# A hybrid decoder step on eight cores: the weight stream interleaved by half groups, and the delta rule in two halves

### What is the reference?

```python
xn = rmsnorm(x, norm_mix)
xl, gl, q, k, v, z, b_raw, a_raw, u_pool, g_lru, g_dn, g_pool = split_cols(xn @ w_in)
# 1. RG-LRU: causal conv of xl, gates r and i by 64x64 blocks, a scan over time
h, h_last = rg_lru(xl, lru_gate_a_w, ..., h0);  o_lru = h * gelu(gl)
# 2. gated DeltaNet: conv + silu of q, k, v; l2norm of q, k; chunked delta rule
o, s_last = gated_delta_rule(qh, kh, vh, beta, g, s0)   # a unit lower triangle per chunk and head is solved
o_dn = rmsnorm(o) * dn_norm_w * silu(z)
# 3. pooling over windows of 2, 4, 8, 16 tokens, then a 256x256 product per group
merged = sigmoid(g_lru)*(o_lru @ w_br_lru) + sigmoid(g_dn)*(o_dn @ w_br_dn) + sigmoid(g_pool)*(o_pool @ w_br_pool)
x = x + merged @ w_out
x = x + square(relu(rmsnorm(x, norm_mlp) @ w_up)) @ w_down
y = rmsnorm(x, norm_final)          # and the states of all three branches are returned
```

### Which lines change?

It does six things at once.

1. The order of the stream: the groups are cut into halves (one tile each), and 5, then 4, then 2 panel tiles stand behind each half. TensorE's program is written as "go on in the stream to place x, then do this small product".
2. The ring has 8 slots from the start; ten more join it one by one, the first at tile 31.
3. The delta rule goes in two halves of four heads, the first at tiles 68 to 75, the second at 89 to 94.
4. The rows that the 16-row elimination needs are spread by a shuffle on VectorE instead of by products with selectors on TensorE; the eight sample triangles are two more blocks of the same elimination.
5. The gates of the LRU are four products with 64x64 weights in the four quadrants of the array, instead of two with 128x128 blocks that are half zeros.
6. The small products of the sample request use 32-row quadrants; keys and queries of a head lie side by side, so that a head's Gram products are two instead of five.

```diff
-RING = 6
+RING = 8
-ORDER = [step for i in range(12) for step in (("p", i), ("t", i))] + [("t", i) for i in range(12, UP)]
+PACE = [5] * 8 + [4] * 8 + [2] * 8
+def stream_order():
+    panels = [("t", i, t) for i in range(UP) for t in range(blocks_of("t", i))]
+    order = []
+    for n, light in enumerate(PACE):
+        order.append(("p", n // 2, n % 2))
+        order += panels[:light]
+        del panels[:light]
+    order += panels
...
-FIRST_OF = {RING + n: GROUP_END[8] + 12 + n for n in range(STEP_SLOTS)}
-FIRST_OF.update({RING + STEP_SLOTS + n: GROUP_END[9] + 11 + n for n in range(OUT_SLOTS)})
-FIRST_OF[CONV_SLOT], FIRST_OF[LRU_SLOT] = GROUP_END[11] + 17, PANEL_END[13] + 15
-FIRST_OF[K_SLOT], FIRST_OF[FRONT_SLOT] = PANEL_END[9] + 17, PANEL_END[7] + 9
+FIRST_OF = {EARLY_SLOT: 31, POOL_SLOT: 104, HEAD_SLOT: 112, HEAD_SLOT2: 113, HEAD_SLOT3: 114, K_SLOT: 118,
+            FRONT_SLOT: 119, CONV_SLOT: 128, GATE_SLOT: 134, LRU_SLOT: 136}
...
 # VectorE: the elimination
+            def row_of(j):
+                n = 15 - j
+                return dve.stream_shuffle(ROWS[j % 2][:, 0:GB * n].rearrange("p (g x) -> p g x", x=n),
+                                          g3(D16[:], 16)[:, :, j + 1:16], [j] * 16 + [16 + j] * 16)
             def eliminate(j):
-                link(tt(t, x[:, :, j:j + 1].to_broadcast([P, HC, n]), rows, ALU.mult))
+                link(tt(t, x[:, :, j:j + 1].to_broadcast([P, GB, n]), rows, ALU.mult))
+                if j < 14:
+                    row_of(j + 1)
                 link(tt(x[:, :, j + 1:16], x[:, :, j + 1:16], t, ALU.subtract))
...
 # TensorE
-                for c in range(2):
-                    mm(ax(0, c * P, P), kn(h, c * P, P), kn(h, c * P, P))
-                mm(ax(0, 256, DT, 0, DT), kn(h, SEQ, DT), kn(h, SEQ, DT))
-                mm(ax(0, 264, OWN), kn(h, P, P), QN[:, h * NT:h * NT + OWN])
-                mm(ax(0, 264 + OWN, DT, 0, DT), kn(h, SEQ, DT), QN[:, h * NT + OWN:(h + 1) * NT])...
+                mm(ax(0, 0, P), kn(h, 0, P), kn(h, 0, P))
+                mm(ax(0, P, KS - P), kn(h, P, P), kn(h, P, KS - P)).then_inc(gram_psum, 1)
...
+            def dn_step(half, s):
+                for hh in range(4):
+                    h, c = 4 * half + hh, int(s > 1)
+                    o, part = ax(0, hh * P, P), slice(hh * P, (hh + 1) * P)
...
-                mm(ax(3, 0, NC), GWT[:, t * P:(t + 1) * P], XLC[j % 2][:, m * NC:(m + 1) * NC]).then_inc(gate_psum, 1)
+                mm(ax(2, 0, NC, 0, 64), w[0:64, 0, 0:64], x[0:64, :])
+                mm(ax(2, 0, NC, 64, P), w[0:64, 1, 0:64], x[0:64, :])
+                mm(ax(3, 0, NC, 64, P), w[64:P, 0, 64:P], x[64:P, :])
+                mm(ax(3, 0, NC, 0, 64), w[64:P, 1, 64:P], x[64:P, :]).then_inc(gate_psum, 1)
...
+            to(51)
+            gram(7)
+            to(52)
+            sample_grams()
+            to(56)
+            merge_a()          # waits for the end of the elimination
+            to(57)
+            merge_a2()
+            to(58.5)
+            merge_v()
+            to(59)
+            merge_d()
+            to(60)
+            merge_v2()
+            to(61)
+            v_t(0, USE_V0)
+            merge_d2()
...
+            to(68.5)
+            dn_step(0, 0)
...
+            to(85)
+            pool_d()
+            to(86)
+            pool_y()
...
+            to(89)
+            dn_step(1, 0)
...
+            to(96)
+            gates(0, 0)
```

More of the change, by code:

```diff
@@ new lines, in blocks_of @@
+def blocks_of(kind, i):
+    return (KW if kind == "d" or BR <= i < OUT else KD) // 2
+def stream_order():
[6 more added lines that the diff above has]
+    order += panels
+    for j in range(NPANEL + 1):
+        order += [("t", UP + j, t) for t in range(8)] if j < NPANEL else []
+        order += [("d", (j - 1, d), t) for d in range(2) for t in range(4)] if j else []
+    return order
@@ L317, in load_x @@
                 sp.dma_start(XRAW[:, lo * N:hi * N], A["x"][:, lo * N:hi * N]).then_inc(x_loaded[i], 16)
[L319 to L325, removed]
+            load_x(0)
+            sp.dma_start(ring[0][:, 0:PANEL], A["w"][0][:, 0:PANEL]).then_inc(head_loaded, 16)
+            load_x(1)
+            sp.dma_start(ring[0][:, PANEL:TILE], A["w"][0][:, PANEL:TILE]).then_inc(ring_full[0], 16)
+            load_x(2)
+            load_x(3)
+            for i in range(1, NTILES):
                 s, _, before = PLAN[i]
@@ L328, in _ @@
                     sp.wait_ge(tile_used, before + 1)
[L329 to L346, removed]
+                if s == EARLY_SLOT and before is None:
+                    sp.wait_ge(rows_ready, 1)
+                    sp.wait_ge(ba_psum, 1)
+                    sp.wait_ge(q_raw, 1)
+                if s == POOL_SLOT and before is None:
+                    sp.wait_ge(aux_psum, USE_POOL_Y + 1)
+                if s == HEAD_SLOT and before is None:
+                    sp.wait_ge(dn_sb[1], 5)
+                    sp.wait_ge(o_psum, 2)
+                    sp.wait_ge(p_stored[0], 16)
+                    sp.wait_ge(p_stored[1], 16)
+                if s == HEAD_SLOT3 and before is None:
+                    sp.wait_ge(s_stored[0], 16)
+                    sp.wait_ge(s_stored[1], 16)
                 if s == K_SLOT and before is None:
                     sp.wait_ge(od_psum, 1)
+                if s == FRONT_SLOT and before is None:
+                    sp.wait_ge(aux_psum, USE_VS1 + 1)
+                    sp.wait_ge(o_done, 1)
                 if s == CONV_SLOT and before is None:
@@ L353, in _ @@
                     sp.wait_ge(tail_done, 12)
+                if s == GATE_SLOT and before is None:
+                    sp.wait_ge(gate_psum, 8)
+                if s == LRU_SLOT and before is None:
+                    sp.wait_ge(h_ready, 4)
                 sp.dma_start(ring[s][:], A["w"][i]).then_inc(ring_full[s], 16)
@@ L380, in _ @@
             pool.sem_inc(consts_ready, 1)
+            pool.tensor_copy(v3(SPREAD8[:], 4), ident[:, None, 0:BL].to_broadcast([P, 4, BL]))
+            for half in range(2):
+                lo = 64 + 4 * half
+                ins = pool.tensor_copy(v3(SPREADH[:, half * P:(half + 1) * P], 4), ident[:, lo:lo + 4, None].to_broadcast([P, 4, BL]))
+            ch.link(ins)
+            for q in range(4):
+                ins = pool.tensor_copy(SMASK[BL * q:BL * (q + 1), :], MASKI[BL * q:BL * (q + 1), BL * q:BL * q + DT])
+                ch.link(ins)
+            pool.memset(VBD0[:], 0.0)
+            pool.memset(VBD1[:], 0.0)
+            pool.memset(VS[:], 0.0)
+            pool.memset(KDS[:], 0.0)
+            ch.link(pool.memset(CST[:], 0.0))
+            pool.sem_inc(clear_done, 1)
             def prefix(g):
@@ new lines, in _, with dn_evac, sample_values @@
+            act.dma_start(SIN[:], A["s_in"]).then_inc(sin_loaded, 16)
+            silu(5)
+            gate_panel(6, 4)
+            def dn_evac(half, s):
+                act.wait_ge(dn_psum[half], s + 1)
+                dst = (UT, S1, None, UT)[s][half]
+                act.activation(dst[:], ax(0), ACT.Copy).then_inc(dn_sb[half], 1)
+            def sample_values(half):
+                act.wait_ge(sd_psum[half], 2)
+                act.wait_ge(clear_done, 1)
+                for q in range(4):
+                    r = slice(BL * q, BL * q + DT)
+                    ins = act.activation(VBD[half][r, q * P:(q + 1) * P], ax(3, half * P, P)[r, :], ACT.Copy)
+                ins.then_inc(sd_sb[half], 1)
@@ L556, in _ @@
+            dn_evac(0, 0)
+            dn_evac(0, 1)
+            sample_values(0)
+            dn_evac(0, 3)
+            own_outputs(0)
+            store_states(0)
+            act.wait_ge(p_stored[0], 16)
+            load(PW[:], A["pool_w"], pw_loaded)
+            load(GWT[:], A["gates"], gwt_loaded)
+            load(PST[0:PB, :], A["pool_in"], pool_loaded)
+            silu(6)
+            gate_panel(7, 5)
+            act.wait_ge(pool_loaded, 16)
             act.dma_start(A["pool_rest"], PST[DT:PB, :]).then_inc(stored, 16)
-            silu(5)
@@ new lines, in _, with gates @@
+            own_outputs(1)
+            store_states(1)
+            root(7, TF[0:104, 4:8], TF[0:104, 0:4])
+            def gates(j, m):
+                act.wait_ge(gate_psum, 2 * j + m + 1)
+                if j and m == 0:
+                    act.wait_ge(h_ready, j)
+                for r in range(2):
+                    for g in range(2):
+                        lo, out = 64 * ((r + g) % 2), slice(64 * r, 64 * (r + 1))
+                        bias = PRM[out, (C_GA, C_GX)[g] + 2 * j + m:(C_GA, C_GX)[g] + 2 * j + m + 1]
+                        dst = (TR, TI)[g][out, m * NC:(m + 1) * NC]
+                        ins = act.activation(dst, ax(2 + r, 0, NC)[lo:lo + 64, :], ACT.Tanh, scale=0.5, bias=bias)
+                ins.then_inc(gate_evac, 1)
@@ L629, in _ @@
             act.activation(groups(OD[:]), panel_by_channel(0, NT), ACT.Copy).then_inc(od_ready, 1)
-            for i in range(4):
```

(281 more changed lines are left out.)

967 lines of the change are left out of this document (413 added, 554 removed).

### What does the profiler show before the change?

How to read it: one execution, slowest core, us unless ns; L and a number is a source line. 1 busy time by engine, 2 the same in 40 slices (tenths; PEclk the granted TensorE clock), 3 DMA queues, 4 the chain that set the end, 5 groups by cost and what they waited for, 6 DMA issues and landing times.

```text
span 942.6 us, 9076 instructions; the slowest of 8 cores (927.6 to 942.6 us)
## 1 busy us (share of the span) xinstructions
PE 753.8 (80%) x3849; PEld 333.7 (35%) x3849; DVE 218.6 (23%) x476; ACT 95.1 (10%) x152; POOL 127.7 (14%) x181
## 2 busy tenths in 40 slices
PE   5899998999999899999879776666666666666665
PEld 4365473656564375646422111111111111111111
DVE  4764725566122112402531110000000000000003
ACT  2221112100000011412220000000000000000000
POOL 1225403124003303044500000000000000000000
PEclk9998997998699999999989999999999999999998
DMA  8989999595359979999999999999999999999994
GB/s 267 330 312 326 288 329 309 184 319 184 130 187 329 337 292 326 343 337 340 341 335 340 343 348 339 340 341 344 344 343 347 341 339 340 348 343 334 339 347 169
DMA packets 42733, 294.05 MB, mean 312 GB/s; under 512 B 5153, under 2 KB 5936, under 8 KB 7492
## 3 DMA queue, kind: packets, MB, share of 16 engines
q1 hardware_dynamic: 39861, 287.61, 89.4%
q10 hardware_dynamic: 2831, 5.86, 2.0%
HBM read 291.74 MB, written 1.70 MB: 311 GB/s over the span
## 4 chain that ended last, share of the span: by engine, by line
DMA 50%; PE 43%; DVE 4%; POOL 1%; ACT 1%; issue 1%; SPq 0%; DVEq 0%; POOLq 0%
DMA b<-in_w 50%; PE main L1254 34%; PE aux L1254 8%; DVE b L689 1%; PE aux L1311 1%; DVE b L696 1%; DVE b L692 1%; POOL b L419 0%; DVE b L703 0%; DVE b L1127 0%; POOL b L418 0%; DVE b L955 0%; SPq L317 0%; SPq L354 0%; DVE b L1016 0%
## 5 line engine op out<-in xcount | busy, mean ns | idle before, releaser
L1254 PE MATMUL main<-b,b 128*40 128x512 f32 (+2 forms) x2752 | 664.8, 556 | 168.3 <-DMA b<-in_w 163.1
L1254 PEld LDWEIGHTS main<-b,b 128*40 128x40 f32 (+2 forms) x2752 | 257.8, 141 | 520.0 <-issue 252.9
L689 DVE TENSOR_TENSOR b<-b 104x512 f32<-104x512 f32 (+8 forms) x37 | 21.3, 576 | 324.1 <-ACT b L664 322.8
L1254 PE MATMUL aux<-b,b 32*32 32x32 f32 (+16 forms) x938 | 79.0, 259 | 13.0 <-DVEq L1135 3.3
L1254 PEld LDWEIGHTS aux<-b,b 32*32 32x32 f32 (+8 forms) x938 | 60.0, 144 | 53.6 <-issue 39.6
L416 POOL TENSOR_TENSOR b<-b,b 128x534 f32<-128x534 f32 x12 | 13.0, 1085 | 298.4 <-DVE b L689 298.3
L419 POOL TENSOR_TENSOR b<-b,b 128x534 f32<-128x534 f32 x36 | 49.5, 1374 | 2.8
L689 DVE TENSOR_TENSOR b<-b,b 128x528 f32<-128x528 f32 (+22 forms) x80 | 45.7, 573 | 14.3 <-DMA b<-in_x 7.8
L418 POOL TENSOR_TENSOR b<-b,b 128x534 f32<-128x534 f32 x36 | 40.0, 1111 | 2.8
L696 DVE SCALAR_TENSOR_TENSOR b<-b,b 128x534 f32<-128x534 f32 (+8 forms) x36 | 19.6, 565 | 26.8 <-ACT b L475 15.0
L671 ACT ACTIVATE b<-aux 128x320 f32<-128x320 f32 x8 | 3.5, 437 | 196.4 <-PE aux L1311 196.4
(11 more groups left out here) (119 smaller groups left out, 201.1 us busy)
## 6 DMA issues: line engine op xcount, KB each, us to landing
b<-in_w SPq DMA_DIRECT2D x272, 1024.0 KB, 30.0
b<-in_x SPq DMA_DIRECT2D x1, 1056.0 KB, 13.3
b<-in_pool_w ACTq DMA_DIRECT2D x1, 1024.0 KB, 13.2
b<-in_gates ACTq DMA_DIRECT2D x1, 1024.0 KB, 11.7
b<-in_x SPq DMA_DIRECT2D x2, 264.0 KB, 7.0
b<-in_x SPq DMA_DIRECT2D x1, 528.0 KB, 11.1
b<-in_s_in ACTq DMA_DIRECT2D x1, 512.0 KB, 16.4
out_p_out<-b ACTq DMA_DIRECT2D x2, 256.0 KB, 8.7
```

What stands on the lines that cost most here:

```text
L689: return dve.tensor_tensor(out, a, b, op)
L1254: return pe.matmul(out, a, b, start=start, stop=stop)
```

### What were the times without the change?

| what | value |
|---|---|
| median of the runs | 943.11 us |
| the profiled execution: its time | 944.31 us |
| the profiled execution: its span (core 1, the slowest of 927.6 to 942.6) | 942.6 us |
| TensorE busy | 753.8 us (80%) |
| VectorE / ScalarE / GpSimd busy | 218.6 / 95.1 / 127.7 us |
| moved by DMA | 294.05 MB, mean 312 GB/s |
| chain that ended last, by engine | DMA 50%, TensorE 43%, VectorE 4% |
| mean granted TensorE clock, by core | 0.958 to 0.976 |

### What was expected?

TensorE and the weight stream share the limit, TensorE pacing up to the last group: tile 112 at 430 us, 442 for the other 145 tiles and a tail of 12 make 884, plus 9 for the elimination: 893 us, range 870 to 914.

### Did it help?

The edit cost 4.5% of the run time.

The changed kernel takes 987.63 us (median), against 943.81 us for the kernel before, timed beside it: 1.045 of its time, interval 1.042 to 1.048. It is slower by 44 us. The profiled execution took 990.76 us; its span on the slowest core is 988.9 us.

What follows compares the result with a forecast made beforehand.

Steps and rivals of the forecast that it cites:

- What bounds the front of the kernel: Up to the last group: the new order levels TensorE and loading, but TensorE still sets the pace.
- The leaner ring: Range of the forecast: the lean ring, together with the moved merges, gives 870 to 914 us.
- The price of the tiles: TensorE up to the last group: 24 group tiles at 7.6 us and 88 panel tiles at 2.0 us are 361 us.
- With about 15 us of waits TensorE is through tile 112 at 430: End of the group stage: 361 us of tiles, 54 of small products and about 15 of waits end at 430 us.
- the merging behind the elimination: TensorE needs the elimination's result with only four panel tiles and a half group to hide behind: 9 us added.
- a piece of the chain of waits: Old kernel, slices 8 to 12: TensorE catches up and finds the stream behind, 16.2 us of products, then 13.0 us waiting.
- the even mix of the tiles: Half group plus panel tiles, work against loading: with five 17.7 against 18.3 us, four 15.7 against 15.2, two 11.7 against 9.1.
- The small products: TensorE: 79 us before; row spreading, Gram and sample products and gates take away roughly 25, leaving 54.
- The rest after tile 112: End of the kernel: loads 15 slots ahead, the other 145 tiles take 442 us, and the tail 12.
- The way to the other side: Conv evacuations queue on VectorE behind the longer elimination, TensorE idles at every group, about 950 us; chance of slower 0.04.

### Why was the prediction wrong?

The prediction said 893 us (870 to 914), with 0.87 for faster; the change measured 987.6, slower by 4.5%. The main cause is that the small products stand too close behind the chains that feed them, so that TensorE, which takes its program in order, idles: its waits for anything but the stream, up to the end of the last group, rose from 8.6 to 56.8 us. With the same products placed up to six tiles later, and two evacuations earlier on VectorE, the kernel took 956.9 us, so at least 31 of the 44 us are places in the two programs alone; with the key groups' convolution on GpSimd cut from four taps to one it took 961.8 us, while the same cut gave the kernel before only 4 us.

Step by step (the groups end at tile 112 of 272):

- **What bounds the front of the kernel: right.** The prediction held that TensorE, not the stream, sets the pace up to the last group. In both kernels the ring was full through that stage: SyncE, which issues the tiles, waited for TensorE to free a slot for 405 of 463 us before and for 459 of 514 us after. The leaner ring, eight slots and one more, did not starve TensorE: its waits for the stream fell from 18.5 to 15.9 us.
- **The price of the tiles: right.** It put 24 group and 88 panel tiles at 361 us; they took 350.5 before and 359.2 after.
- **"With about 15 us of waits TensorE is through tile 112 at 430": the step that failed.** Tile 112 started at 507.6 us. The idle time was 67 us (median over the cores; 16 before). The prediction took the waits of the old order over. It asked of one small product only, the merging behind the elimination, how long the chain before it is and what TensorE has to do meanwhile; there it added 9 us, and 6.9 were measured. For a key group the chain is evacuation, 9 us of convolution on GpSimd, tanh, product and squares, 12.3 us in all; for the second group the new program leaves 5.5 us of panel tiles for it, the old one left 25. The four waits for such squares took 20.5 us, the norm of the last key group 6.7, an evacuation queued behind an LRU scan 7.6. Another 8 us are the time ahead of the first product, which the sum leaves out.
- **It read a piece of the chain of waits wrongly.** It took "16.2 us of products, then 13.0 us of waiting for a tile" for a TensorE that finds no tile. In that stretch of the old kernel, 269 to 300 us, TensorE had two waits:

```profile
PE main L1254 <- DMA b<-in_w: 1.0, 1, 1.0
PE aux L1311 <- DVE b L689: 0.8, 1, 0.8
```

  The piece is the transfer's own time, nearly all of it beside running products. Up to tile 112 all waits for the stream were 18.5 us, half of them before the first product. So the even mix of the tiles had little to win there.
- **The small products: mis-sized.** It put them at 54 us, as 79 less an estimated 25; they were 72.8. The saving was 10 us (82.6 to 72.8), and the row of 79.0 us leaves out the transposes, which stand in a row of their own (16.8 us over the whole kernel). The 64x64 gates about halved theirs (16 products, 11.4 us of TensorE, to 32, 6.0 us). The shuffles took the spreading off TensorE and put it between the steps of VectorE: the elimination took 13.6 us with the sample triangles in it, where the prompt's took 11.2 and the samples' 2.9 more behind it.
- **The rest after tile 112: mis-sized alike in both.** It computed 454 us (145 tiles still to load at 3.05 us, and the tail of 12); it was 474.5 on the slowest core, and 479.5 before. There 149 tiles had still to land, as a tile that is issued has not landed yet (25.5 us in the median), and each took 3.11 us.
- **The way to the other side** named in the prediction, evacuations queued behind a longer elimination, at 950 us, was the right kind of thing, TensorE idling for other engines, but not the wait that came. The evacuation of group 4 did queue behind the elimination, for 10.3 us, and TensorE did not wait for it. One evacuation held TensorE up, for 7.6 of the 56.8 us, and that one stood behind an LRU scan. 0.04 was far too little for a slower kernel.

The clock makes each wait dearer. Behind each of the four waits for the squares the four instructions of the sums took 2.12 or 2.13 us at a granted clock of 0.50, the lower of the two levels of 1.2 and 2.4 GHz. With the small products later TensorE came to them without a wait, and they took 1.05 to 1.16 us at a granted clock of 1.00. The second of the four, first in the changed kernel, then with the small products later:

```profile
105.89 2.13 PE L1316 MATMUL aux<-b,b 128*128 128x264 f32 x4 [6.84 <-ACT b L516]
```

```profile
104.63 1.16 PE L1316 MATMUL aux<-b,b 128*128 128x264 f32 x4
```

The panel tile behind the first took 3.4 instead of 1.9 us. The low clock cost 29.8 us of TensorE's time up to tile 112, 20.4 before, and 16.3 with the short convolution. The Trainium skill (TensorE: Matmul & The Clock Gate, "What's actually happening") has these two rates and the lower one as the state of an idle array. At these waits the trace agrees. Elsewhere it does not: the clock also fell where TensorE had no idle time. Between tiles 72 and 88 of the kernel with later products the low clock cost 8.6 us (median over the cores) with no wait at all; on every core it fell to 0.50 while TensorE did the first pooling products, 32 instructions of 40 columns one behind the other. On the slowest core these products, and then the stretch at the low clock (busy TensorE, granted clock, DMA share, GB/s):

```profile
334.44 7.37 PE L1316 MATMUL aux<-b,b 120*128 120x40 f32 x32
```

```profile
337.30:357.80 20.50, 20.50 (x70) 0.50 0.67 223
```

Halving the groups is not the main cause. With the first eight groups whole again and all else as changed the kernel took 987.8 us; by the median over the cores it gained 8 us at most.

What stays open are the last 12 us of the kernel with later products (1.013 of the kernel before). The new ring, the quadrants and the shuffles all stand in that kernel, so together, gains and losses set off, they cost no more than that; no run took them one by one. Cutting the elimination to four of its fifteen rows, beside an earlier evacuation, brought it level with the kernel before by the median over the cores (945.4 against 946.0 us), which points at the elimination's wait (13.6 us there). How much is owed to the LRU gates, ahead of which TensorE waited for 8.1 us up to tile 112 in that kernel and not at all before, was not settled.

### What carries over to other kernels?

Where an engine works a hand-ordered program, a new order of its main work moves every small step against the chains on the other engines: write down, for each small step, how long its inputs take after the step that starts them and how much work stands between, before counting on the better mix. Cutting the work between two such points can be a loss even if the total work falls, as it did here, and it can cost the low clock behind each wait as well. A piece in the chain of waits that is named after a transfer need not be idle time of the engine; the list of waits by engine tells that.

### What did the runs show of the hardware?

- A chain's length on GpSimd reached the end of the kernel nearly in full. One tap of the convolution is 1.08 to 1.21 us of multiplying and 1.32 to 1.44 us of adding on 128x534 elements; leaving three out in four groups, about 30 us of GpSimd work (127.6 to 97.6 us busy), gave 26 us in the changed kernel and 4 in the kernel before.
- A row shuffle of 128x270 elements took VectorE 0.45 us, as much as a product of two operands on the same elements, 0.44 us. The Trainium skill (VectorE: DVE Perf Modes, "The perf-mode tier table") has the shuffle at single rate, like a float32 product of two tensors, which agrees:

```profile
235.21 0.45 DVE L1006 STREAM_SHUFFLE b<-b 128x270 f32<-128x270 f32 x1
235.70 0.44 DVE L740 TENSOR_TENSOR b<-b,b 128x270 f32<-128x270 f32 x1
```

- Four products with 64x64 weights in the four quadrants (eight instructions, 64x267) took 0.68 us together at the full clock; the two 128x128 products with 267 columns that they replace took about 1.4 us (11.4 us for 16, each of two instructions that overlap).
